# A transformer block with 32 experts: attention products turned, and ten places for weights in place of nine

## The edit

In the attention stage the product with v is computed the other way round, so that its result comes out with the features on the partitions and needs no transposes of its own. For that the probabilities are divided by their sums before they are transposed, by GpSimd. Scores run four groups ahead in place of three, with six buffers of probabilities. The transfers that GpSimd issued are issued by ScalarE.

In the expert loop there are ten places. Two sets of four hold the gate/up units of even and odd experts, and one set of two holds the down units of every expert. When an expert's last job has used gate/up unit u, SyncE loads unit u of the expert after the next; when it has used down unit d, unit d of the next expert. The last expert's down units go to places of the even gate/up set, the second in two transfers. The final normalisation is cut into halves between ScalarE and VectorE.

The constants, the places and the last loads:

```diff
-ARENA = 21300
+ARENA = 25396
 UNITS = 6
-RING = 9
-TURN = 3
+RING = 10
+TURN = 2
 GU_UNITS = 4
+GU_PLACES = [[0, 1, 4, 5], [3, 6, 8, 7]]
+DOWN_PLACES = [9, 2]
...
-        def place(m, u):
-            return (UNITS * m + u) % RING
+        def place(m, u, last=False):
+            if u < GU_UNITS:
+                return GU_PLACES[m][u]
+            return GU_PLACES[0][u - GU_UNITS] if last else DOWN_PLACES[u - GU_UNITS]
...
+        def load_last_down(sp, d):
+            u = GU_UNITS + d
+            src = dn_v[E - 1:E, :, 4 * d:4 * d + 4, :].rearrange("a p k n -> p (a k) n")
+            to = weights(1, u, True)
+            if d == 0:
+                sp.dma_start(to, src).then_inc(arrived[place(1, u, True)], 16)
+            else:
+                sp.dma_start(to[:, 0:2, :], src[:, 0:2, :]).then_inc(arrived[place(1, u, True)], 16)
+                sp.dma_start(to[:, 2:4, :], src[:, 2:4, :]).then_inc(L["dn_end"], 16)
```

SyncE, the first loads:

```diff
             sp.wait_ge(S["ada_ps"], 6)
-            load(sp, 0, 0, 4)
-            load(sp, 0, 0, 5)
-            sp.wait_ge(S["wo_ps"], 2)
             load(sp, 0, 0, 2)
             load(sp, 0, 0, 3)
+            sp.wait_ge(S["oT_sb"], 4)
+            load(sp, 0, 0, GU_UNITS)
+            sp.wait_ge(S["wo_ps"], 2)
+            load(sp, 0, 0, GU_UNITS + 1)
+            load(sp, 1, 1, 0)
             sp.wait_ge(S["h2_ok"], 2 * TH)
-            load(sp, 1, 1, 0)
+            load(sp, 1, 1, 1)
             load(sp, 1, 1, 2)
...
-            load(sp, 1, 1, 1)
+            load(sp, 1, 1, 3)
```

SyncE, the loads in the loop:

```diff
-                for u in range(UNITS):
-                    ahead, nu = divmod(u + RING, UNITS)
-                    if isinstance(e, int) and e + ahead >= E:
-                        break
-                    sp.wait_ge(used[u], jobs_done)
-                    load(sp, e + ahead, (m + ahead) % TURN, nu)
+            def follow(turn, m):
+                e = turn * TURN + m
+                jobs_done = jobs_up_to(e)
+                for u in range(GU_UNITS):
+                    sp.wait_ge(used[u], jobs_done)
+                    load(sp, e + 2, m, u)
+                for u in range(GU_UNITS, UNITS):
+                    sp.wait_ge(used[u], jobs_done)
+                    load(sp, e + 1, 1 - m, u)
...
-            follow(E // TURN * TURN, 0)
+            jobs_done = jobs_up_to(E - 2)
+            for d in range(2):
+                sp.wait_ge(used[d], jobs_done)
+                load_last_down(sp, d)
```

GpSimd: the rows' transfers go to ScalarE's queue:

```diff
-            for i, v in enumerate(SPREAD):
-                pool.dma_start(bc[v], rows_dram[i].partition_broadcast(P)).then_inc(L[f"bc{v}"], 16)
+            for i, (mixer, b, heads) in enumerate(GROUPS):
+                K, n = (b + 1) * P, len(heads)
+                p3 = p_sb[:, i % PB, :].rearrange("p (n k) -> p n k", n=n)
+                pool.wait_ge(S["inv_ok"], i + 1)
+                nc.gpsimd.tensor_tensor(p3, p3, sums_of(i).unsqueeze(2).to_broadcast([P, n, K]),
+                                        ALU.mult).then_inc(S["p_ok"], 1)
```

TensorE, attention:

```diff
-                        last = mm(ps[:, 4 + part % 2, h * VD:(h + 1) * VD], pT[:, i % 2, j * P:(j + 1) * P],
-                                  vals[:, kb, h * VD:(h + 1) * VD], start=(kb == 0), stop=(kb == b))
+                        last = mm(ps[64 * (h % 2):64 * (h % 2) + 64, 4 + part % 2, (h // 2) * P:(h // 2 + 1) * P],
+                                  vals[:, kb, h * VD:(h + 1) * VD], pT[:, i % 2, j * P:(j + 1) * P],
+                                  start=(kb == 0), stop=(kb == b))
...
-            project(0, 0, range(KC // 2))
-            pe.wait_ge(S["o_ok"], 4)
-            outputs_turned(2)
-            outputs_turned(3)
-            project(0, 1, range(KC // 2))
...
+            project(0, 0, range(KC))
+            pe.wait_ge(S["oT_sb"], 4)
+            project(0, 1, range(KC)).then_inc(S["wo_ps"], 1)
```

TensorE, down product:

```diff
-                    if ends:
-                        keep_clock(1 + d, TR)
-                    pe.wait_ge(arrived[place(m, GU_UNITS + d)], arrival(turn, m, GU_UNITS + d))
+                    if ends and d == 0:
+                        keep_clock(1, TR)
+                    pe.wait_ge(arrived[place(m, GU_UNITS + d, ends)], arrival(turn, m, GU_UNITS + d, ends))
                     for k in range(4):
+                        if ends and (d, k) == (1, 2):
+                            pe.wait_ge(L["dn_end"], 16)
```

VectorE, attention:

```diff
+            def inverse(i):
+                dve.wait_ge(S["exp_ok"], i + 1)
+                v.reciprocal(sums_of(i), sums_of(i)).then_inc(S["inv_ok"], 1)
...
-                    v.tensor_tensor(o_sb[:, b, mixer * 512:(mixer + 1) * 512].rearrange("p (h d) -> p h d", h=HEADS),
-                                    ps[:, 4 + part % 2, :].rearrange("p (h d) -> p h d", h=HEADS),
-                                    rrec.unsqueeze(2).to_broadcast([P, HEADS, VD]), ALU.mult).then_inc(S["o_ok"], 1)
+                    v.tensor_copy(oT[:, 4 * mixer:4 * mixer + 4, b * P:(b + 1) * P],
+                                  ps[:, 4 + part % 2, :].rearrange("p (c s) -> p c s", c=4)).then_inc(S["oT_sb"], 1)
```

VectorE, the end; ScalarE squares each half by itself:

```diff
+                v.tensor_tensor(out_sb[:, t, 512:D], ps[:, 2 * t + 1, :], bc[GT2][:, 512:D], ALU.mult).then_inc(
+                    S["u_far"], 1)
...
+                v.scalar_tensor_tensor(out_sb[:, t, :], out_sb[:, t, :], rstd[:, t:t + 1], xs[:, t, :],
+                                       ALU.mult, ALU.add).then_inc(S["res_ok"], 1)
...
-    nc = _bacc.Bacc("TRN2", target_bir_lowering=False, num_devices=1)
+    nc = _bacc.Bacc("TRN2", target_bir_lowering=False, num_devices=1, dynamic_dma_scratch_size=512)
```

More of the change, by code:

```diff
@@ L57 @@
 SC_BANK = [0, 1, 6]
+PB = 6
 GROUPS = []
@@ L158, in build @@
         xn = take([P, TH, D], start=base_q)
-        s_sb = take([P, 3, 512], start=base_w)
-        p_sb = take([P, 3, 512], start=base_w + 1536)
-        pT = take([P, 2, 512], start=base_w + 3072)
+        p_sb = take([P, PB, 512], start=base_w)
+        pT = take([P, 2, 512], start=base_w + 512 * PB)
         assert base_w + 4096 <= base_q
-        o_sb = take([P, TH, D], start=base_q)
         b_gu_f = take([3 * E, 2 * F], start=base_qT)
@@ L224, in build, with nmax, sums_of @@
         ssq, rms, rstd = small[:, 44:52], small[:, 52:60], small[:, 60:68]
-        nmax = small[:, 68:80]
         rsum = small[:, 80:112]
-        rrec = small[:, 112:120]
         nb_neg = small[:, 120:122]
         gsum = small[:, 122:124]
+        def nmax(i, n):
+            at_n = (68, 72, 76, 112, 116, 124)[i % PB]
+            return small[:, at_n:at_n + n]
+        def sums_of(i):
+            mixer, b, heads = GROUPS[i]
+            first = (2 * mixer + b) * HEADS + heads[0]
+            return rsum[:, first:first + heads[-1] - heads[0] + 1:heads[1] - heads[0]]
         ones = small[:, 128:129]
@@ L237, in build @@
             "x", "c", "cst", "bada", "gain", "gcol", "wq", "wkv", "relb", "bgu", "adaA", "adaB", "winA", "winQ", "winK",
-            "winV", "gt1", "wo", "sh2", "sc2", "gt2", "rows", f"bc{GT1}", f"bc{SH2}", f"bc{SC2}", f"bc{GT2}", "wr", "bd")}
+            "winV", "gt1", "wo", "sh2", "sc2", "gt2", "rows", f"bc{GT1}", f"bc{SH2}", f"bc{SC2}", f"bc{GT2}", "wr", "bd", "dn_end")}
         for n in ("adaA", "adaB", "gt1", "sh2", "sc2", "gt2"):
@@ L280, in build, with arrival, weights @@
         w_om = ring[:, 2:4, :].rearrange("p a b -> p (a b)").rearrange("p (k n) -> p k n", k=KC)
-        def place(m, u):
-            return (UNITS * m + u) % RING
[L286 to L292, removed]
+        def place(m, u, last=False):
+            if u < GU_UNITS:
+                return GU_PLACES[m][u]
+            return GU_PLACES[0][u - GU_UNITS] if last else DOWN_PLACES[u - GU_UNITS]
+        def arrival(turn, m, u, last=False):
+            if u < GU_UNITS:
+                return 16 * (turn + 1)
+            return 16 * (E // TURN + 1) if last else 16 * (turn * TURN + m + 1)
+        def weights(m, u, last=False):
+            return ring[:, place(m, u, last), :].rearrange("p (k n) -> p k n", k=2 if u < GU_UNITS else 4)
         def load(sp, e, m, u):
@@ L364, in _, with jobs_up_to @@
             sp.wait_ge(S["hb_ok"], 3 * TH)
-            load(sp, 1, 1, 1)
+            load(sp, 1, 1, 3)
             sp.wait_ge(S["tab_ok"], 1)
-            def follow(e, m):
-                jobs_done = sp.value_load(tab[0:1, bass.ds(T_J + 1 + e, 1)], min_val=1, max_val=JOBS)
-                for u in range(UNITS):
-                    ahead, nu = divmod(u + RING, UNITS)
-                    if isinstance(e, int) and e + ahead >= E:
-                        break
-                    sp.wait_ge(used[u], jobs_done)
-                    load(sp, e + ahead, (m + ahead) % TURN, nu)
-            with sp.Fori(0, E // TURN) as turn:
-                for m in range(TURN):
-                    follow(turn * TURN + m, m)
-            follow(E // TURN * TURN, 0)
+            def jobs_up_to(e):
+                return sp.value_load(tab[0:1, bass.ds(T_J + 1 + e, 1)], min_val=1, max_val=JOBS)
+            def follow(turn, m):
```

(119 more changed lines are left out.)

41 lines of the change are left out of this document (8 added, 33 removed).

## The program it belongs to

```python
def _mla_attention(q_nope, q_rope, k_nope, k_rope, v):
    ...
        s = jnp.where(mask, s, -1e30)
        p = jax.nn.softmax(s, axis=-1).astype(v.dtype)
        return jnp.einsum('bhqk,bkhd->bqhd', p, v)
...
def _moe(h, w_router, b_router, w_gu, b_gu, w_down, b_down):
    ...
    def expert_block(args):
        xb, eb = args
        gu = xb @ w_gu[eb] + b_gu[eb]
        gate = jnp.minimum(gu[:, :D_EXPERT], SWIGLU_LIMIT)
        up = jnp.clip(gu[:, D_EXPERT:], -SWIGLU_LIMIT, SWIGLU_LIMIT)
        glu = gate * jax.nn.sigmoid(gate * SWIGLU_ALPHA)
        return ((up + 1) * glu) @ w_down[eb] + b_down[eb]
    ...
def reference(...):
        ...
        mod = jax.nn.silu(c) @ w_ada[l] + b_ada[l]
        sh1, sc1, gt1, sh2, sc2, gt2 = jnp.split(mod, 6, axis=-1)
        h = _rmsnorm(x, g_pre_mix[l]) * (1 + sc1[:, None, :]) + sh1[:, None, :]
        ...
        o = jnp.concatenate([o_a, o_b], axis=-1) @ w_o[l]
        x = x + gt1[:, None, :] * _rmsnorm(o, g_post_mix[l])
        h = _rmsnorm(x, g_pre_ffn[l]) * (1 + sc2[:, None, :]) + sh2[:, None, :]
        f = _moe(h, w_router[l], b_router[l], w_gu[l], b_gu[l], w_down[l], b_down[l])
        x = x + gt2[:, None, :] * _rmsnorm(f, g_post_ffn[l])
```

## Baseline

| | |
|---|---|
| median of 3 runs | 1182.06 us (1179.1 to 1183.44) |
| the profiled execution's own time | 1184.16 us |
| its span | 1182.2 us |
| TensorE busy | 967.1 us (82%), mean granted clock 0.931 |
| VectorE, ScalarE, GpSimd busy | 259.0, 188.8, 42.7 us |
| HBM read | 447.09 MB, 379 GB/s over the span |
| gate/up and down loads | 128 and 64 of 2048 KB |
| chain that ended last | SyncE's queue 45%, TensorE 35%, DMA 11%, VectorE 4% |

### One profiled run, no edit

One profiled execution on the slowest core, in us unless ns is written; L12 is line 12 of the kernel. 1 busy time (PEld: TensorE's weight loads), 2 busy tenths in 40 slices (PEclk: granted clock), 3 DMA queues, 4 the chain that ended last, 5 costly groups with the idle time before them and its releaser, 6 DMA issues.

```text
span 1182.2 us, 17674 instructions
## 1 busy us (share of the span) xinstructions
PE 967.1 (82%) x7002; PEld 397.7 (34%) x7003; DVE 259.0 (22%) x551; ACT 188.8 (16%) x338; POOL 42.7 (4%) x33
## 2 busy tenths in 40 slices
PE   4897998999998666666799987667778699889976
PEld 2574755433333121112233332112222233323322
DVE  1167534312111111111112111111111112112113
ACT  1102524111211111111112111111111111211112
POOL 1070012000000000000000000000000000000000
PEclk9998998799999898887999997888989999989998
DMA  9989557799999999999999999999999993999994
GB/s 349 349 301 363 209 221 291 288 416 367 419 418 418 418 418 418 418 418 418 418 419 418 418 418 417 417 418 417 419 418 417 417 417 124 419 418 419 418 416 198
DMA packets 83955, 448.51 MB, mean 379 GB/s; under 512 B 4340, under 2 KB 6460, under 8 KB 51068
## 3 DMA queue, kind: packets, MB, share of 16 engines
q1 hardware_dynamic: 82684, 445.77, 93.2%
q0 software_dynamic: 832, 2.39, 0.6%
q10 hardware_dynamic: 416, 0.00, 0.0%
HBM read 447.09 MB, written 1.06 MB: 379 GB/s over the span
## 4 chain that ended last, share of the span: by engine, by line
SPq 45%; PE 35%; DMA 11%; DVE 4%; issue 3%; ACT 1%; POOL 0%; DVEq 0%; ACTq 0%; POOLq 0%
SPq L300 43%; DMA mem<-in_w_gu_dram 9%; PE ps L795 8%; PE ps L817 4%; PE ps L773 4%; PE ps L507 2%; PE ps L608 2%; PE ps L813 2%; DMA mem<-in_w_in_dram 2%; PE ps L452 1%; PE ps L520 1%; PE ps L741 1%; PE ps L499 1%; PE ps L636 1%; PE ps L659 1%
## 5 line engine op out<-in xcount | busy, mean ns | idle before, releaser
L773 PE MATMUL ps<-mem 128*32 128x512 f32 x1472 | 212.4, 718 | 104.8 <-DMA mem<-in_w_gu_dram 104.8
L795 PE MATMUL ps<-mem 128*64 128x512 f32 x896 | 201.0, 602 | 23.6 <-DMA mem<-in_w_gu_dram 23.6
L773 PEld LDWEIGHTS ps<-mem 128*32 128x32 f32 x1472 | 45.5, 121 | 247.8 <-DMA mem<-in_w_gu_dram 159.0
L795 PEld LDWEIGHTS ps<-mem 128*64 128x64 f32 x896 | 64.7, 138 | 152.7 <-issue 112.5
L1299 DVE TENSOR_SCALAR mem<-ps 64x512 f32<-64x512 f32 x23 | 15.7, 683 | 453.2 <-PE ps L773 453.2
L1011 ACT ACTIVATE mem<-mem 128x512 f32<-128x512 f32 x37 | 23.3, 630 | 511.7 <-DVE mem L1299 315.0
L817 PE MATMUL ps<-mem 128*64 128x512 f32 x448 | 99.2, 595 | 4.3 <-DVE mem L1313 4.3
L813 PE MATMUL ps<-mem 128*32 128x512 f32 x736 | 86.4, 601 | 14.3 <-DVE mem L1313 9.3
L741 PE MATMUL ps<-mem 64*128 64x512 f32 x296 | 78.0, 647 | 0.0
L1304 DVE TENSOR_SCALAR mem<-ps 128x512 f32<-128x512 f32 x14 | 9.7, 692 | 282.0 <-PE ps L795 282.0
L685 PE MATMUL ps<-mem 128*128 128x64 bf16 x1824 | 67.9, 196 | 0.0
(11 more groups left out here) (208 smaller groups left out, 673.6 us busy)
## 6 DMA issues: line engine op xcount, KB each, us to landing
mem<-in_w_gu_dram SPq DMA_DIRECT2D x128, 2048.0 KB, 25.6
mem<-in_w_down_dram SPq DMA_DIRECT2D x64, 2048.0 KB, 30.6
mem<-in_w_ada_dram SPq DMA_DIRECT2D x11, 2048.0 KB, 16.7
mem<-in_w_in_dram SPq DMA_DIRECT2D x3, 2048.0 KB, 19.1
mem<-in_w_o_dram SPq DMA_DIRECT2D x1, 4096.0 KB, 22.5
mem<-in_w_ada_dram SPq DMA_DIRECT2D x2, 1024.0 KB, 18.7
mem<-rows POOLq DMA_DIRECT2D x4, 512.0 KB, 5.7
mem<-in_w_in_dram SPq DMA_DIRECT2D x1, 1664.0 KB, 20.0
```

Source lines behind the costliest of these rows:

```text
L773: last = mm(ps[FEW * g:FEW * g + FEW, GATE, :], xgT[:, kk * SLOT:kk * SLOT + FEW], weights(m, u)[:, k, 512 * g:512 * g + 512], start=False ...
L795: last = mm(ps[SLOT * g:SLOT * g + SLOT, GATE + bank, :], xgT[:, kk * SLOT:(kk + 1) * SLOT], weights(m, u)[:, k, bank * F + 512 * g:bank * ...
```

## A guess before measuring

The weight stream was taken as the bound in the expert loop, at 419 GB/s or 5.0 us per 2 MiB unit. Terms: 1182 - 6 + 33 + 5 = 1214 us, taken as 1211; range 1190 to 1226, 0.84 for slower.

## On the chip

Run time went up by 3.4%.

The kernel after takes 1221.79 us (median of 4 runs, 1220.98 to 1222.81) where the kernel before takes 1181.61 (of four runs, one more than in the table of before): a ratio of 1.0339, with a 95% interval of 1.0319 to 1.0359. That is slower by 40 us, inside the range of 1190 to 1226, and 11 us above the predicted 1211. The profiled execution itself took 1220.98 us, its span is 1219.2 us, 37.0 more than the span before.

What follows compares the result with a forecast made beforehand.

Steps and rivals of the forecast that it cites:

- What bounds the loop: Expert loop: the weight stream at 419 GB/s is the bound, and every moment it has nothing to load is paid at the end.
- Slack from 15 us to none: Expert loop, last job pending: before, three units of the next expert could load, 15 us; after, none.
- The sizes in the loop: Standstill in the expert loop: 10 us at full-full, 9 at full-few, 34 instead of 20 at three jobs; sum +33 us.
- The start: Early: one more unit fits the idle stream, 2 us of output transposes go; with that phase's two-job expert, -6 us.
- that phase's own two-job expert: Early phase: a two-job expert counted within the net -6 us, without a size of its own.
- The end: Last expert: last gate/up must follow the previous down; 8.7 us after the last byte instead of 1.9; net +5 us.
- the queue's order: Expert loop: next expert's four gate/up units queued ahead of this expert's down units, filling all ten places; slack 15 us to none.
- The rivals: Prediction's own: the queue's order never empties it, only early and final savings remain, 1174 us; 0.10 for faster.
- The lower granted clock in the loop: Follow-up's rival: idle before down lowers TensorE's clock, places free late; fillers would save 10 us or more; no chance given.
- The attention stage with GpSimd in its chain: Follow-up's rival, ahead of the loop: turned products with GpSimd cost; nine places stay at 1190 us or more; no chance given.
- the transfers on ScalarE's queue: Follow-up's rival: the issue waits come from the new attention stage or ScalarE's queue; 1188 us stay; no chance given.

## Afterwards

### Why the prediction was right, with an end that cost more

The main cause of the 40 us, as measured: the new assignment of places leaves the weight stream no slack at an expert of two or three jobs and at the end. With the rest of the change kept (attention stage, ScalarE's queue, split normalisation), and nine places in ring order with loading in the order of use put back, the kernel took 1175.4 us in place of 1221.8. That run also had 17 tiny products added early, which only keep the loop's code where it was; without them it took 1188.0 us, for the reason told under the hardware below. With ten places kept, but in ring order too, it took 1181.6 us.

- **What bounds the loop.** The prediction said the weight stream, with every standstill paid at the end. Both kernels move the same bytes, so that the standstills must sum to the difference of the spans (37.1 us for 37.0) and prove nothing by that. What bears the prediction out is that outside the start, the end and the holes at experts of several jobs the stream runs at 418 GB/s in both, and that a higher clock on TensorE there left the time no shorter.
- **Slack from 15 us to none.** It said that three units of the next expert could be loaded while a last job was pending, and none after. The full-full expert near 610 us cost nothing before and 10.3 us after; between its down units and the next load SyncE issues nothing for 30 us.
- **The sizes in the loop.** Forecast were 10 us of standstill at an expert of two full jobs (full-full), 9 at one whose second job has at most 32 tokens (full-few; its terms of 3.5, 1.7 and 3 us give 8.2), 34 in place of 20 at the one of three jobs, together +33. Measured were 10.3, 8.6 and 34.3 in place of 20.9, together +32.3.
- **The start.** Forecast was -6 net of that phase's own two-job expert, measured -4.4. The savings named were 7 us, which leaves 1 us for that expert, and this 1 us was not worked out. Ahead of 205 us the stream was idle for 51.0 us in place of 59.3, 8.3 less (55.9 with nine places and the new attention stage, so about 5 us go with the tenth place); from there to 330 us it stood 3.9 us more than before, with a hole of 11.6 us at the early full-full expert. Both parts were forecast too small, and the errors partly cancel.
- **The end.** This is the step that was mis-sized: "8.7 us pass after the last byte where 1.9 did: +7, less 2 (a guess) for the split normalisation: +5". Measured was +9.2. The ordering was right, the last gate/up does follow the last but one down product. From the last but one expert's last down unit to the end of the last down product the sum counted 18.7 us, and it took 24.0. What it left out are the four filler products (they only keep TensorE's clock up) between the last expert's gate/up units, 3.8 us, and a pause of 1.5 us ahead of its first gate/up unit. In the kernel before these fillers ran while TensorE waited for weights, with another 1.1 us to wait behind each pair, and cost nothing; here they stand on the path. With them and a fifth one ahead of the down product taken out the kernel took 1217.0 us, 4.8 less. The 2 us guessed for the split normalisation were some 0.5: from the end of the last down product to the end of the span it is 11.9 us before and 11.4 after. And the 1.9 us for before were some 4 (the stream is down to 4 GB/s by 1166 us, the last product ends at 1170.3), an error the other way.
- **The reason named for it: the queue's order.** This holds in part. With the down units issued first and the places kept, the kernel took 1211.6 us: the end and the full-few expert recovered (12.4 us in place of 24.8, 2.6 in place of 8.6), the full-full experts did not (11.1 us), and the start lost 15 us more. The order and the single pair of down places belong together; the order alone accounts for 10 us net.
- **The rest of the distance.** The sum was 1214, from which 1211 was taken without a reason, and away from what was measured. With start, loop and end at their measured sizes the sum would be 1219. The remaining 3 us lie between the profiled executions, in which these sizes were measured, and the medians: that of before took 1184.16 us where its median is 1181.61, that of after 1220.98 where it is 1221.79.

The rivals fell. The lower granted clock in the loop (0.83 at 330 to 560 us) isn't the cause: with fillers that lift it to 0.95 the kernel took 1225.7 us, 3.9 more, and the hole near 610 us stayed (10.2 us). The attention stage with GpSimd in its chain and the transfers on ScalarE's queue don't cost either: they are all in the run with nine places at 1175.4 us, which is faster than the kernel before by 0.6% (ratio 0.9937, 0.9915 to 0.996). The loop's shorter turn isn't the cause: the kernel after has fewer instruction transfers (0.26 MB) than the kernel before (0.31), and 16.8 us of waits for issue ahead of an expert's first product where that has 19.7.

Left open: what ten places in ring order are worth. That kernel took 1181.6 us, but its turn of five experts brought 1.47 MB of instruction transfers and 67 us of waits for issue (9.7 us of them at the three-job expert, whose hole was 27 us), and a form with less code wasn't tried. Its stream ran at 413 to 417 GB/s through the two-job expert near 610 us, so the assignment, not the number of places, made the hole there.

### What to carry to other kernels

Count the slack of a prefetching ring at the moment when the consumer waits, in bytes that may still be loaded, and hold it against the longest time for which one item can keep its places. More places don't help if the order of loading spends them on data that is needed later than what is missing; a buffer of its own for one kind of operand, one item deep, is the ring's real depth. Fillers that keep a clock up are free only while the engine waits for something else, so look at them again whenever the order of arrival changes. And when a loop's body or the code ahead of it has changed, compare the instruction transfers before reading the time as the effect of the change.

### What the runs showed of the hardware that had not been expected

Where a loop's code begins can cost more than a percent. Two kernels with nine places that differ only in 17 tiny products ahead of the loop (68 instructions: the page counts 34 products and 34 weight loads more) took 1188.0 and 1175.4 us. The slower one moved 1.52 MB of instructions in 93 transfers, the faster one 0.31 MB in 19, so that a transfer is about 16 KB; TensorE's waits for issue ahead of an expert's first product were 94 us and 23 us. The longest of them, 10.6 us, is twice what a unit of weights takes to arrive. From 300 to 1100 us, within the loop, the slower kernel has 71 instruction transfers and the faster one none, so that the faster one holds its whole turn of three experts and the slower one fetches code again all along.

The Trainium skill, in "Advanced Engine Details and Errata", section "ISA Cache", gives 128 KB on TensorE, in lines of 16 KB or 256 instructions. The size of the transfers agrees with that. The same section says "Only 2 cache lines!", and for TensorE the faster run does not bear that out: it has 1304 products and 1300 weight loads from 330 to 560 us, at 30.1 us an expert some 340 of both for each, so that a turn of three experts has over 1000, twice what two lines of 256 would hold, and yet nothing is fetched again. How many lines there are, and why the one place of the loop fits and the other doesn't, no run here shows.
